# Float32 matmuls in place of three products on split operands, with a ring of eight weight buffers, in a two-layer trunk kernel

## The chip, the cores and the metric

The kernel runs on one core of a Trainium2 chip. The metric is the device time of one execution in microseconds (us); lower is better. The median of the runs is given, and beside it one execution that the hardware profiler recorded instruction by instruction.

## What is computed

The reference is a small decoder trunk on 512 tokens with 1024 features, in float32. It has two layers; each is a half-weighted SwiGLU block, a mixer, and another half-weighted SwiGLU block. The first mixer is retention, the second is sparse attention.

```python
D_MODEL, SEQ, D_FF, DEPTH = 1024, 512, 2816, 2

def swiglu(h, w_in, w_out):
    gate, up = jnp.split(h @ w_in, 2, axis=-1)
    return (jax.nn.silu(gate) * up) @ w_out

def reference(x, ...):
    for layer in range(DEPTH):
        x = x + 0.5 * swiglu(rmsnorm(x, norm_ffn1[layer]), w_ffn1_in[layer], w_ffn1_out[layer])
        h = rmsnorm(x, norm_mix[layer])
        if layer % N_MIXERS == 0:
            x = x + retention(h, ret_w_in[j], ret_w_out[j])
        else:
            x = x + dsa_attention(h, dsa_w_in[j], ...)
        x = x + 0.5 * swiglu(rmsnorm(x, norm_ffn2[layer]), w_ffn2_in[layer], w_ffn2_out[layer])
    return rmsnorm(x, final_norm)
```

Nearly all the arithmetic is in products of the 512 tokens with weight matrices. The attention scores, the top-128 choice of the sparse attention and the retention's recurrence are small beside them.

## The kernel before

**Layout.** Activations lie with features on the 128 partitions and the 512 tokens along the free dimension: `x_res` is the residual stream, eight chunks of 128 x 512. The weights are streamed from memory in units of at most 128 x 2048 float32 (1 MB), each used once. The program has six sublayers in order (`SUBLAYERS`: ffn, ret, ffn, ffn, dsa, ffn); loop variable `s` is the sublayer and `u` the unit. Every engine has its own instruction stream, and semaphores tie them together: SP (SyncE) issues the loads, ACT (ScalarE), DVE (VectorE) and POOL (GpSimd) prepare and finish operands, PE (TensorE) multiplies.

**Split operands.** PE multiplies here in the type `float32r`, which keeps fewer bits of an operand than float32. To come near a float32 product each operand is held as two parts, a rounded high part and the remainder: ACT writes `w_hi` (line 478) from `w_raw`, DVE writes `w_lo` as the difference (L740; POOL does four units of the sparse attention, L438). The activations have the parts `xn_hi` (L482) and `xn_lo` (L746), the gated product of a SwiGLU block `gated_hi` (L495) and `gated_lo` (L777), retention's result `ret_hi`/`ret_lo`, the latents and the attention's output likewise (`latent_*`, `o_*`; DVE L957, L1083). One 128 x 128 block of weights then costs three matmuls, high by high, high by low and low by high, which all accumulate in one bank of PSUM (`product`, L1129 to L1131; `product_by_token`, L1135 to L1137, where the activations are the stationary operand).

**Order of the work.** A SwiGLU sublayer has 22 input steps: each takes one unit, sums eight blocks into one bank for the gate and eight into another for the value (`from_stream`), and then DVE and ACT form silu(gate) times value from them. It then has eight output tiles of 22 blocks each, of which DVE adds each to `x_res` (L782). As soon as a chunk of `x_res` is updated, ACT and DVE write its `xn_hi` and `xn_lo` for the next sublayer, while POOL sums its squares for the norm (L388, L391). The norm's factor is applied after the products, so PE need not wait for it. In retention and in the sparse attention there are also matmuls on plain float32 operands: scores and outputs of retention (L1248, L1258), the indexer's dot products (L1364), logits and results of the attention (L1375, L1421).

**Buffers and waits.** There are two buffers each of `w_raw`, `w_hi` and `w_lo`. A load waits until the split of the unit two before has been made (`w_lo_made`), the split waits until PE has finished the unit two before (`unit_done`), and PE waits for the split. The streams of the SwiGLU sublayers are written as hardware loops.

Of the kernel before, what the change touches and what calls it, by code (L numbers as in the profile page):

```python
# [6 lines left out]

P = 128
# [10 lines left out]
RANK = 256  # L37
# [6 lines left out]

UNIT = 2048
HALF_TILES = FF_TILES // 2
# [6 lines left out]

# [20 lines left out]
FP32, FP32R = mybir.dt.float32, mybir.dt.float32r  # L74
ALU = mybir.AluOpType
ACT = mybir.ActivationFunctionType

# [5 lines left out]

# [4 lines left out]

# [9 lines left out]

# [3 lines left out]

# [6 lines left out]

def build(nc, ctx, x_in, w_ffn_in, w_ffn_out, w_ret_in, w_ret_out, w_dsa, w_dsa_idx,
# [29 lines left out]
    arena = top  # L141

    gated_hi = place("gated_hi", FF_TILES * SEQ, FP32R)
    gated_lo = place("gated_lo", FF_TILES * SEQ, FP32R)
    rot_cos = place("rot_cos", SEQ)
    rot_sin = place("rot_sin", SEQ)
    decay = place("decay", SEQ)

    top = arena
    ret_hi = place("ret_hi", RET_TILES * SEQ, FP32R)  # L150
    ret_lo = place("ret_lo", RET_TILES * SEQ, FP32R)
# [9 lines left out]
    assert top <= arena + 8 * FF_TILES * SEQ  # L161
# [3 lines left out]
    o_hi = nc.alloc_sbuf_tensor_at("o_hi", [P, HEADS * SEQ], FP32R, offset=arena)  # L165
# [4 lines left out]
    o_lo = nc.alloc_sbuf_tensor_at("o_lo", [P, HEADS * SEQ], FP32R, offset=top)  # L170
    latent_hi = [place(f"latent_hi{n}", SEQ, FP32R) for n in range(4)]
    latent_lo = [place(f"latent_lo{n}", SEQ, FP32R) for n in range(4)]
# [20 lines left out]
    def sem(name):  # L193
        return ctx.enter_context(nc.semaphore(name))

# [3 lines left out]
    gate0_hi_made, gate0_lo_made = sem("gate0_hi_made"), sem("gate0_lo_made")  # L200
    x_squared, x_squares_added = sem("x_squared"), sem("x_squares_added")
    decay_loaded, decay_reloaded = sem("decay_loaded"), sem("decay_reloaded")
    raw_loaded = [sem(f"raw_loaded{n}") for n in range(2)]
    w_hi_made, w_lo_made = sem("w_hi_made"), sem("w_lo_made")
# [3 lines left out]
    xn_hi_made, xn_lo_made = sem("xn_hi_made"), sem("xn_lo_made")  # L208
# [10 lines left out]
    gated_hi_made, gated_lo_made = sem("gated_hi_made"), sem("gated_lo_made")  # L219
# [13 lines left out]
    latent_hi_made, latent_lo_made, k_idx_made = (  # L233
        sem("latent_hi_made"), sem("latent_lo_made"), sem("k_idx_made"))
# [8 lines left out]
    o_done, o_hi_made, o_lo_made = sem("o_done"), sem("o_hi_made"), sem("o_lo_made")  # L243
# [5 lines left out]

# [10 lines left out]

    POOL_SPLITS = (DSA_UNITS - DSA_OUT_UNITS - 2, DSA_UNITS - DSA_OUT_UNITS + 2)
# [14 lines left out]

    def unit_size(u):

        for s, kind in enumerate(SUBLAYERS):  # L280
            n = u - FIRST_UNIT[s]
            if n < UNITS_OF[kind]:
                if kind == "ffn" and n >= FFN_IN_UNITS:
                    return OUT_UNIT
                return DSA_SIZES[n] if kind == "dsa" else UNIT

# [31 lines left out]
    def _(sp):  # L318
        def load(u, source, pair=0):

            if u >= 2:
                sp.wait_ge(w_lo_made, u - 1 + 2 * pair)
            sp.dma_start(w_raw[u % 2][:, :source.shape[-1]], source).then_inc(raw_loaded[u % 2], 16)

        for s, kind in enumerate(SUBLAYERS):
            u0 = FIRST_UNIT[s]
            if kind == "ffn":
                f = SUBLAYERS[:s].count("ffn")
                first = 0
                if s == 0:  # L330

                    half = UNIT // 2
                    sp.dma_start(w_raw[0][:, :half], w_ffn_in[0][:, :half]).then_inc(gate0_loaded, 16)
# [4 lines left out]
                    sp.dma_start(w_raw[0][:, half:], w_ffn_in[0][:, half:]).then_inc(raw_loaded[0], 16)  # L338
                    load(1, w_ffn_in[1])
# [3 lines left out]
                    first = 1  # L343
                with sp.Fori(0, FFN_IN_UNITS // 2 - first) as i:
                    for n in range(2):
                        load(u0 + 2 * first + n, w_ffn_in[2 * i + (f * FFN_IN_UNITS + 2 * first + n)], i)
                with sp.Fori(0, FFN_OUT_UNITS // 2) as i:
                    for n in range(2):
                        load(u0 + FFN_IN_UNITS + n, w_ffn_out[2 * i + (f * FFN_OUT_UNITS + n)], i)
            elif kind == "ret":  # L350
                with sp.Fori(0, RET_IN_UNITS // 2) as i:
                    for n in range(2):
                        load(u0 + n, w_ret_in[2 * i + n], i)
                with sp.Fori(0, RET_OUT_UNITS // 2) as i:
                    for n in range(2):
                        load(u0 + RET_IN_UNITS + n, w_ret_out[2 * i + n], i)
# [13 lines left out]
    def _(pool):  # L370
# [9 lines left out]
        def sum_norm_squares(s, chunk_ready):  # L380
# [21 lines left out]
            else:  # L402

                with pool.Fori(0, CHUNKS - int(s == len(SUBLAYERS))) as k:
                    chunk(k)
# [8 lines left out]
        for s, kind in enumerate(SUBLAYERS):  # L414
# [18 lines left out]
            if kind == "dsa":  # L433
                def split_unit(u):
# [19 lines left out]
                for n, b in enumerate(DSA_BLOCKS):  # L454
# [6 lines left out]
                    if n == 0:  # L461
                        split_unit(u0 + POOL_SPLITS[0])
# [1095 lines left out]
```

## Time and profile before

| | before |
|---|---|
| median of 3 runs | 2121.63 us (2121.43 to 2123.03) |
| span of the profiled execution | 2124.3 us |
| busy share: PE, weight loads of PE, DVE, ACT, POOL | 98%, 79%, 45%, 28%, 12% |
| moved by DMA | 188.73 MB, mean 89 GB/s |

The profiled execution's own time is its span, 2.7 us above the median. PE (matmul) and PEld (the load of the stationary operand into the array) are shown as two engines because they overlap. A matmul's duration in the trace reaches from its start to the arrival of its last result, so the durations of consecutive matmuls overlap, and what a matmul costs in a dense stream is the distance from one start to the next. "Idle before" is the time for which an engine did nothing before an instruction, with what released it. PEclk is the share of full clock that was granted to TensorE.

### The profile page before, as it was taken

The numbers are of one execution on the slowest core, as the hardware profiler recorded it, in microseconds if no ns is written. First come the engines' busy times: TensorE is split into PE (matmuls) and PEld (weight loads), VectorE is DVE, ScalarE is ACT, GpSimd is POOL, SyncE is SP. The second block draws the span as 40 slices with busy tenths as digits, with TensorE's granted clock in tenths as the row PEclk, the third lists the DMA queues.
The fourth block names the chain that finished last, engine by engine and source line by source line (L and its number), as shares of the span: only waits on it lengthen the run. The fifth ranks groups of instructions, "written<-read, shape, count | busy, mean of one in ns | idle before, by whom it ended". The sixth has DMA issues, their size and how long they took to land.

```text
span 2124.3 us, 23288 instructions
## 1 busy us (share of the span) xinstructions
PE 2075.9 (98%) x9138; PEld 1679.5 (79%) x9138; DVE 960.4 (45%) x1173; ACT 592.6 (28%) x705; POOL 245.0 (12%) x155
## 2 busy tenths in 40 slices
PE   7999999999999999999999999999988899999997
PEld 5888888777877887888888788888866778888886
DVE  5444434433533444444434444443369754444322
ACT  4222222232222312222222222222155423222210
POOL 3000022111010231000022000002212050000121
PEclk9999999999999999999999999999989999999998
DMA  4222222222222222222223222222221022222221
GB/s 174 99 99 99 75 95 95 95 80 86 79 75 90 80 99 80 99 99 99 72 93 112 99 98 88 91 80 95 86 90 41 21 80 91 90 96 93 82 95 67
DMA packets 30962, 188.73 MB, mean 89 GB/s; under 512 B 3584, under 2 KB 3584, under 8 KB 14656
## 3 DMA queue, kind: packets, MB, share of 16 engines
q1 hardware_dynamic: 30672, 187.25, 25.3%
q0 software_dynamic: 240, 0.79, 0.1%
q8 instruction: 35, 0.57, 0.1%
q14 instruction: 15, 0.12, 0.0%
HBM read 185.92 MB, written 2.10 MB: 89 GB/s over the span
## 4 chain that ended last, share of the span: by engine, by line
PE 94%; DVE 3%; issue 1%; ACT 1%; DMA 0%; POOL 0%; POOLq 0%; DVEq 0%; SPq 0%; ACTq 0%
PE bank L1129 28%; PE bank L1130 28%; PE bank L1131 28%; PE bank L1135 2%; PE bank L1137 2%; PE bank L1136 2%; PE bank L1258 2%; DVE xn_lo L746 1%; PE bank L1248 1%; PE bank L1375 1%; PE bank L1364 1%; DVE w_lo L740 0%; PE bank L1412 0%; PE bank L1421 0%; DVE temp L1078 0%
## 5 line engine op out<-in xcount | busy, mean ns | idle before, releaser
L1129 PE MATMUL bank<-xn_hi,w_hi 128*128 128x512 f32 x1672 | 659.9, 395 | 17.2 <-DVE xn_lo L746 17.1
L1130 PE MATMUL bank<-xn_lo,w_hi 128*128 128x512 f32 x1672 | 653.5, 391 | 0.0
L1131 PE MATMUL bank<-xn_hi,w_lo 128*128 128x512 f32 x1672 | 653.0, 391 | 0.0
L478 ACT ACTIVATE w_hi<-w_raw 128x2048 fp32r<-128x2048 f32 (+2 forms) x195 | 335.7, 1721 | 1034.7 <-PE bank L1131 987.9
L740 DVE TENSOR_TENSOR w_lo<-w_raw,w_hi 128x2048 fp32r<-128x2048 f32 (+2 forms) x191 | 406.1, 2126 | 286.0 <-ACT w_hi L478 285.9
L1129 PEld LDWEIGHTS bank<-xn_hi,w_hi 128*128 128x128 f32 x1672 | 314.9, 188 | 89.8 <-DVE xn_lo L746 13.0
L1130 PEld LDWEIGHTS bank<-xn_lo,w_hi 128*128 128x128 f32 x1672 | 315.2, 189 | 67.0 <-issue 2.2
L1131 PEld LDWEIGHTS bank<-xn_hi,w_lo 128*128 128x128 f32 x1672 | 315.1, 188 | 66.9
L1129 PE MATMUL bank<-gated_hi,w_hi 128*128 128x512 f32 x704 | 279.1, 396 | 0.0
L1130 PE MATMUL bank<-gated_lo,w_hi 128*128 128x512 f32 x704 | 279.1, 396 | 0.0
L1131 PE MATMUL bank<-gated_hi,w_lo 128*128 128x512 f32 x704 | 279.1, 396 | 0.0
L766 DVE TENSOR_TENSOR temp<-bank,r_norm 128x512 f32<-128x512 f32 x88 | 60.9, 691 | 396.1 <-PE bank L1131 370.8
L388 POOL TENSOR_TENSOR square<-x_res 128x512 f32 (+1 forms) x51 | 54.7, 1072 | 1465.3 <-DVE x_res L782 1459.9
L1131 PEld LDWEIGHTS bank<-gated_hi,w_lo 128*128 128x128 f32 x704 | 132.6, 188 | 32.3
L1130 PEld LDWEIGHTS bank<-gated_lo,w_hi 128*128 128x128 f32 x704 | 132.6, 188 | 32.3
L1129 PEld LDWEIGHTS bank<-gated_hi,w_hi 128*128 128x128 f32 x704 | 132.6, 188 | 32.3
L391 POOL TENSOR_TENSOR square_sum<-square_sum,square 128x512 f32<-128x512 f32 x51 | 132.2, 2592 | 4.0
L782 DVE SCALAR_TENSOR_TENSOR x_res<-bank,x_res 128x512 f32 (+1 forms) x48 | 33.1, 690 | 211.5 <-PE bank L1131 211.5
L495 ACT ACTIVATE gated_hi<-temp 128x512 f32 (+1 forms) x88 | 55.6, 632 | 215.8 <-DVE temp L774 215.8
L777 DVE TENSOR_TENSOR gated_lo<-temp,gated_hi 128x512 f32 (+1 forms) x88 | 60.9, 692 | 78.2 <-ACT gated_hi L495 78.2
L746 DVE SCALAR_TENSOR_TENSOR xn_lo<-x_res,gains,xn_hi 128x512 fp32r<-128x512 f32 (+1 forms) x48 | 80.2, 1683 | 3.4 <-ACT xn_hi L482 3.4
L1135 PE MATMUL bank<-w_hi,xn_hi 128*128 128x512 f32 (+1 forms) x192 | 68.1, 355 | 0.0
(154 smaller groups left out, 1597.6 us busy)
## 6 DMA issues: line engine op xcount, KB each, us to landing
w_raw<-w_ffn_in SPq DMA_DIRECT2D x87, 1024.0 KB, 4.8
w_raw<-w_ffn_out SPq DMA_DIRECT2D x64, 704.0 KB, 4.0
w_raw<-w_ret_in SPq DMA_DIRECT2D x24, 1024.0 KB, 4.8
w_raw<-w_ret_out SPq DMA_DIRECT2D x8, 1024.0 KB, 4.8
w_raw<-w_dsa SPq DMA_DIRECT2D x8, 1024.0 KB, 4.7
x_res<-x_in SPq DMA_DIRECT2D x4, 512.0 KB, 7.0
out<-x_res SPq DMA_DIRECT2D x8, 256.0 KB, 2.2
w_raw<-w_ffn_in SPq DMA_DIRECT2D x2, 512.0 KB, 6.8
```

The source lines that it names most:

```text
L388: nc.gpsimd.tensor_tensor(square[:, :], cols(x_res, k), cols(x_res, k), ALU.mult)\
L391: nc.gpsimd.tensor_tensor(square_sum[:, :], square_sum[:, :], square[:, :], ALU.add)\
L478: nc.scalar.activation(w_hi[u % 2][:, :size], w_raw[u % 2][:, :size], copy)\
L495: nc.scalar.activation(cols(hi, index), gate, copy).then_inc(gated_hi_made, 1)
L740: nc.vector.tensor_tensor(w_lo[u % 2][:, :size], w_raw[u % 2][:, :size], w_hi[u % 2][:, :size].bitcast(FP32), ALU.subtract)\
L746: nc.vector.scalar_tensor_tensor(cols(xn_lo, k), cols(x_res, k), gain(norm, k), cols(xn_hi, k).bitcast(FP32), ALU.mult, ALU.subtract)\
L766: nc.vector.tensor_tensor(cols(temp, 2 * slot), gate[:, :], r_norm[:, :], ALU.mult)
L777: nc.vector.tensor_tensor(cols(lo, index), gate, cols(hi, index).bitcast(FP32), ALU.subtract).then_inc(gated_lo_made, 1)
L1129: mm(to, w_hi[slot][:, at:at + width], hi, start=start, stop=False)
L1130: mm(to, w_hi[slot][:, at:at + width], lo, start=False, stop=False)
L1131: return mm(to, w_lo[slot][:, at:at + width], hi, start=False, stop=stop)
L1135: mm(to, hi, w_hi[slot][:, at:at + width], start=start, stop=False)
```

## The change

Every product becomes one matmul on float32 operands. There is no splitting: the buffers `w_hi`, `w_lo`, `xn_lo`, `gated_lo` and their like are gone, with the instructions that wrote them. The weights are read by PE straight from a ring of eight buffers (`ring`), and the load of unit u waits only until PE has finished unit u - 8. The hardware loops are written out. The order of the products, the banks they go to, and all work outside the products stay as they were.

The diff shows, in this order, the buffers, SP's load, PE's product, one of POOL's splits in the sparse attention, and DVE's part of a SwiGLU step.

```diff
-    xn_hi = place("xn_hi", CHUNKS * SEQ, FP32R)
-    xn_lo = place("xn_lo", CHUNKS * SEQ, FP32R)
-    w_raw = [place(f"w_raw{n}", UNIT) for n in range(2)]
-    w_hi = [place(f"w_hi{n}", UNIT, FP32R) for n in range(2)]
-    w_lo = [place(f"w_lo{n}", UNIT, FP32R) for n in range(2)]
+    xn = place("xn", CHUNKS * SEQ)
+    ring = [place(f"ring{n}", UNIT) for n in range(RING)]
...
-            if u >= 2:
-                sp.wait_ge(w_lo_made, u - 1 + 2 * pair)
-            sp.dma_start(w_raw[u % 2][:, :source.shape[-1]], source).then_inc(raw_loaded[u % 2], 16)
+            if u >= RING:
+                sp.wait_ge(unit_done, u - RING + 1)
+            sp.dma_start(ring[u % RING][:, :source.shape[-1]], source).then_inc(loaded[u % RING], 16)
...
-        def product(to, slot, at, hi, lo, start, stop, width=P):
-
-            mm(to, w_hi[slot][:, at:at + width], hi, start=start, stop=False)
-            mm(to, w_hi[slot][:, at:at + width], lo, start=False, stop=False)
-            return mm(to, w_lo[slot][:, at:at + width], hi, start=False, stop=stop)
+        def product(to, u, at, moving, start, stop, width=P):
+            return mm(to, ring[u % RING][:, at:at + width], moving, start=start, stop=stop)
...
-                    pool.wait_ge(w_hi_made, u + 1)
-                    pool.wait_ge(w_lo_made, u)
-                    nc.gpsimd.tensor_tensor(w_lo[u % 2][:, :], w_raw[u % 2][:, :],
-                                            w_hi[u % 2][:, :].bitcast(FP32), ALU.subtract)\
-                        .then_inc(w_lo_made, 1)
...
-            gate = cols(temp, 2 * slot)
             dve.wait_ge(silu_done, count)
-            nc.vector.tensor_tensor(gate, gate, cols(temp, 2 * slot + 1), ALU.mult)\
-                .then_inc(gated_done, 1)
-            dve.wait_ge(gated_hi_made, count)
-            nc.vector.tensor_tensor(cols(lo, index), gate, cols(hi, index).bitcast(FP32),
-                                    ALU.subtract).then_inc(gated_lo_made, 1)
+            nc.vector.tensor_tensor(cols(gated, index), cols(temp, 2 * slot), cols(temp, 2 * slot + 1),
+                                    ALU.mult).then_inc(gated_done, 1)
```

On PE, the middle of the first unit of the program read as follows before: three matmuls for each block of weights, then the four one-column matmuls that sum the squares (L1152). The numbers behind `w_hi` and `w_lo` name the buffer.

```order
L1129 MATMUL bank<-xn_hi,w_hi_54 128x512
L1130 MATMUL bank<-xn_lo,w_hi_54 128x512
L1131 MATMUL bank<-xn_hi,w_lo_56 128x512
L1152 MATMUL bank<-ones,square_sum 128x1 x4
L1129 MATMUL bank<-xn_hi,w_hi_55 128x512
L1130 MATMUL bank<-xn_lo,w_hi_55 128x512
L1131 MATMUL bank<-xn_hi,w_lo_57 128x512
```

Of the changed kernel the same place, up to the third unit; `x16` is sixteen in a row, the whole of a unit:

```order
L882 MATMUL bank<-xn,ring_51 128x512 x16
L899 MATMUL bank<-ones,square_sum 128x1 x4
L882 MATMUL bank<-xn,ring_52 128x512 x8
L906 MATMUL bank<-diagonal,ones 128x512
L882 MATMUL bank<-xn,ring_52 128x512 x8
L882 MATMUL bank<-xn,ring_53 128x512 x16
```

A block of weights that took three rows takes one, and what stands between the units is where it was.

On POOL, in the sparse attention, the four splits of weight units stood between the masks of the indexer's scores (L458) and the sums for the next norm (L383):

```order
L445 TENSOR_TENSOR r_col_109<-mean_sq_108,minus_half 128x4
L448 MEMSET select_bias 128x128
L450 AFFINE_SELECT select_bias<-select_bias 128x128
L458 AFFINE_SELECT idx_scores<-idx_scores 128x128
L438 TENSOR_TENSOR w_lo_56<-w_raw_52,w_hi_54 128x2048
L458 AFFINE_SELECT idx_scores<-idx_scores 128x128 x2
L438 TENSOR_TENSOR w_lo_57<-w_raw_53,w_hi_55 128x2048
L438 TENSOR_TENSOR w_lo_56<-w_raw_52,w_hi_54 128x2048
L438 TENSOR_TENSOR w_lo_57<-w_raw_53,w_hi_55 128x2048
L383 MEMSET square_sum 128x512
```

In the changed kernel they are gone and nothing takes their place:

```order
L380 TENSOR_TENSOR r_col_103<-mean_sq_102,minus_half 128x4
L383 MEMSET select_bias 128x128
L385 AFFINE_SELECT select_bias<-select_bias 128x128
L393 AFFINE_SELECT idx_scores<-idx_scores 128x128 x3
L327 MEMSET square_sum 128x512
```

## Rows read from the trace of the kernel before

**Rows 1.** The page's first line, and engines' shares of the chain that ended last.

```profile
span 2124.3 us, 23288 instructions
...
PE 94%; DVE 3%; issue 1%; ACT 1%; DMA 0%; POOL 0%; POOLq 0%; DVEq 0%; SPq 0%; ACTq 0%
```

**Rows 2.** Groups of matmuls by form: xcount | busy us, mean ns | idle before, releasers.

```profile
L1129 PE MATMUL bank<-xn_hi,w_hi 128*128 128x512 f32 x1664 | 656.8, 395 | 17.2 <-DVE xn_lo L746 17.1 <-DVE w_lo L794 0.2
...
L1129 PE MATMUL bank<-gated_hi,w_hi 128*128 128x512 f32 x704 | 279.1, 396 | 0.0
...
L1129 PE MATMUL bank<-ret_hi,w_hi 128*128 128x512 f32 x128 | 50.7, 396 | 0.0
...
L1135 PE MATMUL bank<-w_hi,xn_hi 128*128 128x512 f32 x128 | 49.8, 389 | 0.0
...
L1129 PE MATMUL bank<-o_hi,w_hi 128*128 128x512 f32 x64 | 25.5, 398 | 0.0
...
L1135 PE MATMUL bank<-w_hi,xn_hi 128*128 128x256 f32 x64 | 18.3, 287 | 0.0
...
L1129 PE MATMUL bank<-latent_hi,w_hi 128*128 128x512 f32 x40 | 16.6, 414 | 0.8 <-DVE latent_lo L957 0.8
```

**Rows 3.** Timeline of PE, input steps: first and last of 56 consecutive matmuls.

```profile
1394.69 0.39 PE L1130 MATMUL bank<-xn_lo,w_hi 128*128 128x512 f32 x1
...
1407.16 0.39 PE L1131 MATMUL bank<-xn_hi,w_lo 128*128 128x512 f32 x1
```

**Rows 4.** Timeline of PE, output tile: first and last of 89 consecutive matmuls.

```profile
1407.39 0.40 PE L1129 MATMUL bank<-gated_hi,w_hi 128*128 128x512 f32 x1
...
1428.00 0.40 PE L1130 MATMUL bank<-gated_lo,w_hi 128*128 128x512 f32 x1
```

**Rows 5.** Timeline of PE, retention head: plain float32 matmuls, then split ones again.

```profile
429.49 4.48 PE L1248 MATMUL bank<-q_rot,k_rot 128*128 128x512 f32 x16
433.80 8.80 PE L1258 MATMUL bank<-scores,v_tok 128*128 128x512 f32 x32
442.36 0.48 PE L1129 MATMUL bank<-xn_hi,w_hi 128*128 128x512 f32 x1
```

**Rows 6.** Line L1258 by itself: its weight loads, ns min/median/max.

```profile
L1258 PEld LDWEIGHTS bank<-scores,v_tok x128: 190/190/192, 433.7 to 682.7; 128*128 128x128 f32 x128
```

**Rows 7.** Waits of PE in total (us, times, longest), and one at a sublayer's start.

```profile
PE bank L1129 <- DVE xn_lo L746: 17.1, 10, 9.2
...
387.18 0.50 PE L1129 MATMUL bank<-xn_hi,w_hi 128*128 128x512 f32 x1 [1.31 <-DVE xn_lo L746]
```

**Rows 8.** Windows: length, PE, PEld, DVE, ACT, POOL busy, PEclk, DMA share, GB/s.

```profile
388.70:392.10 3.40, 3.40 (x11) 2.72 (x11) 1.04 (x5) 0.00 (x0) 1.02 (x1) 0.51 0.29 120
...
1581.60:1592.80 11.20, 11.18 (x16) 3.99 (x16) 10.92 (x34) 4.46 (x8) 0.29 (x1) 0.50 0.23 91
...
1646.30:1651.60 5.30, 5.16 (x19) 4.51 (x20) 5.30 (x18) 1.74 (x6) 0.00 (x0) 0.50 0.57 198
433.80:442.30 8.50, 8.50 (x33) 5.32 (x32) 2.68 (x3) 1.90 (x4) 2.41 (x2) 1.00 0.36 125
```

**Rows 9.** Timeline of DVE and of POOL in the sparse attention.

```profile
1558.16 1.14 DVE L950 TENSOR_SCALAR latents<-latents,r_col 128x256 f32<-128x256 f32 x4 [1.75 <-POOL r_col L445]
...
1575.22 5.43 DVE L950 TENSOR_SCALAR latents<-latents,r_col 128x256 f32<-128x256 f32 x4
...
1642.78 3.49 DVE L1078 TENSOR_SCALAR temp<-temp,row_inv 128x256 f32<-128x256 f32 x1
```

**Rows 10.** POOL at the same two places.

```profile
1576.00 4.50 POOL L438 TENSOR_TENSOR w_lo<-w_raw,w_hi 128x2048 fp32r<-128x2048 f32 x1 [0.26 <-ACT w_hi L478]
...
1641.15 4.51 POOL L438 TENSOR_TENSOR w_lo<-w_raw,w_hi 128x2048 fp32r<-128x2048 f32 x1 [15.63 <-ACT w_hi L478]
```

**Rows 11.** DMA issues: KB each, median us from issue to landing; and the first window.

```profile
w_raw<-w_ffn_in SPq DMA_DIRECT2D x87, 1024.0 KB, 4.8
...
0.00:13.00 13.00, 3.81 (x8) 2.33 (x9) 6.37 (x5) 7.83 (x12) 6.97 (x13) 1.00 0.84 298
```

More of the change, by code:

```diff
@@ L45 @@
 UNIT = 2048
+RING = 8
 HALF_TILES = FF_TILES // 2
@@ L147, in build @@
     decay = place("decay", SEQ)
+    arena = top
+    gated = place("gated", FF_TILES * SEQ)
     top = arena
-    ret_hi = place("ret_hi", RET_TILES * SEQ, FP32R)
-    ret_lo = place("ret_lo", RET_TILES * SEQ, FP32R)
+    ret_gated = place("ret_gated", RET_TILES * SEQ)
     q_rot = place("q_rot", 2 * SEQ)
@@ L169, in build @@
     latents = nc.alloc_sbuf_tensor_at("latents", [P, 2 * BLOCKS * RANK], FP32, offset=v_at)
-    o_lo = nc.alloc_sbuf_tensor_at("o_lo", [P, HEADS * SEQ], FP32R, offset=top)
-    latent_hi = [place(f"latent_hi{n}", SEQ, FP32R) for n in range(4)]
-    latent_lo = [place(f"latent_lo{n}", SEQ, FP32R) for n in range(4)]
+    latent_t = [place(f"latent_t{n}", SEQ) for n in range(4)]
     k_idx = place("k_idx", SEQ)
@@ L337, in _ @@
                             .then_inc(x_loaded[k // 2], 16)
-                    sp.dma_start(w_raw[0][:, half:], w_ffn_in[0][:, half:]).then_inc(raw_loaded[0], 16)
-                    load(1, w_ffn_in[1])
+                    sp.dma_start(ring[0][:, half:], w_ffn_in[0][:, half:]).then_inc(loaded[0], 16)
+                    for n in range(1, RING):
+                        load(n, w_ffn_in[n])
                     sp.dma_start(rot_cos[:, :], rotary_in[0]).then_inc(rotary_loaded, 16)
@@ L342, in _ @@
                     sp.dma_start(decay[:, :], decay_in[0]).then_inc(decay_loaded, 16)
[L343 to L349, printed above, removed]
-            elif kind == "ret":
[L351 to L356, printed above, removed]
+                    first = RING
+                for n in range(first, FFN_IN_UNITS):
+                    load(u0 + n, w_ffn_in[f * FFN_IN_UNITS + n])
+                for n in range(FFN_OUT_UNITS):
+                    load(u0 + FFN_IN_UNITS + n, w_ffn_out[f * FFN_OUT_UNITS + n])
+            elif kind == "ret":
+                for n in range(RET_IN_UNITS):
+                    load(u0 + n, w_ret_in[n])
+                for n in range(RET_OUT_UNITS):
+                    load(u0 + RET_IN_UNITS + n, w_ret_out[n])
             else:
@@ L402, in sum_norm_squares @@
             else:
-                with pool.Fori(0, CHUNKS - int(s == len(SUBLAYERS))) as k:
+                for k in range(CHUNKS - int(s == len(SUBLAYERS))):
                     chunk(k)
@@ L512, in _ @@
                 act.wait_ge(x_loaded[k // 2], 16)
-            stream_hi(0, k)
-        act.wait_ge(raw_loaded[0], 16)
-        nc.scalar.activation(w_hi[0][:, half:], w_raw[0][:, half:], copy).then_inc(w_hi_made, 1)
+            stream(0, k)
         for k in range(POOL_CHUNKS, CHUNKS):
@@ L524, in _ @@
             if kind == "ffn":
[L525 to L549 removed]
+                copy_broadcast(("norm", s), r_norm)
+                for step in range(FF_TILES):
+                    silu_gate(tile0 + step + 1, step % 2)
+                if not last:
+                    for d in range(CHUNKS):
+                        residual(s, d)
             elif kind == "ret":
@@ L1190, in _ @@
-                in_pair(0, 0)
-                with pe.Fori(0, FFN_IN_UNITS // 2 - 1) as i:
-                    in_pair(1, i)
-                def out_tile(d, n, pair):
+                for step in range(FF_TILES):
+                    n, u = step % 2, u0 + step
+                    late = int(s == 0)
+                    if step == 0 and s == 0:
+                        pe.wait_ge(gate0_loaded, 16)
+                    else:
+                        wait_unit(u)
+                    if step >= 2:
+                        pe.wait_ge(temp_filled, tile0 + step - 1)
+                    from_stream(bank[2 * n], u, 0, CHUNKS * s if step == 0 else None)
+                    if step == 0 and not late:
+                        sum_over_features(norm)
+                    if step == 1 and late:
+                        broadcast(norm)
+                    if step == 0 and s == 0:
+                        wait_unit(0)
+                    from_stream(bank[2 * n + 1], u, CHUNKS).then_inc(unit_done, 1)
+                    if step == 0:
+                        (sum_over_features if late else broadcast)(norm)
@@ L1202, in out_tile @@
                             if d == 0:
[L1203 to L1205 removed]
+                                pe.wait_ge(gated_done, tile0 + k + 1)
+                            done = product(bank[4 + d % 2][:, :], u, kk * P, cols(gated, k), k == 0,
+                                           k == FF_TILES - 1)
                         done.then_inc(unit_done, 1)
[L1208 to L1212 removed]
             elif kind == "ret":
```

390 lines of the change are left out of this document (91 added, 299 removed).

## Prediction

> **What bounds the kernel now.** I read four views. First the chain of work that ended last: 94% of the span goes through PE [rows 1], so the time is PE's, and what matters of any other engine is only where it makes PE wait. Second the groups of matmuls by form, for how many products there are [rows 2]. Third PE's timeline in dense stretches, because durations overlap there and only the distance from start to start is a cost. In an input step of a SwiGLU sublayer 56 matmuls start in 12.47 us from first to last, 0.2267 us each [rows 3]; in an output tile 89 start in 20.61 us, 0.2342 us each [rows 4]. A block of weights takes three of them: 0.680 or 0.703 us. Why the second kind is 3% slower I don't know; the groups on `gated`, `ret`, `o` and `latent` have the longer durations, and I take 0.703 for all of these. Fourth the waits: PE's longest in total is 17.1 us on `xn_lo`, 9.2 of it the start of the program [rows 7].
>
> **The products, which decide.** Counts [rows 2], each standing for a product of three: 1664 + 128 on `xn`, and by the code 8 more with 72 weight columns, 1800 at 0.680 = 1224 us. 704 + 128 + 64 + 40, and by the code 16 more by token on the latents, 952 at 0.703 = 669 us. 64 products are 256 columns wide; I estimate them at a bit over half of 0.680, 0.36 each, 23 us. Together 1916 us, 90% of the span.
>
> What one float32 product of this shape costs, this trace already shows, since retention and the attention use plain float32. Such a matmul leaves two records: the code issues 64 matmuls at L1258 in four heads, 16 in one, and the timeline has x32 in one head [rows 5]. From 433.80 to the next product at 442.36 these 16 matmuls, four each of 512, 384, 256 and 128 columns, take 8.56 us for 5120 columns, 0.856 us for 512. The eight at L1248, two of each width, take 4.31 us for 2560 columns, 0.862 us for 512. I take 0.86, in two halves of 0.43. So one matmul costs more than the three it replaces: 0.86 against 0.68 or 0.70. The float32 type moves four columns' worth of time for each column, split operands three, and the 5 to 9% that the split matmuls lose to their short spacing does not make up for that. New sum: (1800 + 952) x 0.86 = 2367 us, and 64 x 0.43 = 27 us, together 2394 us. **The products grow by 478 us.** With 0.856 it is 467, with 0.862 it is 483.
>
> **What the removed work gives back.** The splits of weights and activations on ACT and DVE lie beside PE and are worth nothing except where PE waits for them. These places are few.
> - Start of the program: the first matmul waits to 9.2 us for `xn_lo`, and later ones of that unit 3 to 4 us more [rows 7]. Without the splits PE needs only the first load of weights, the first chunk of x and one ACT copy: I estimate about 1 us earlier and no later waits, less about 1 us because more of the first products fall in the time at half clock. Gain 4.5 us.
> - Start of each of the four later SwiGLU and retention sublayers that follow on an output tile: PE waits 1.31 to 1.5 us for the last `xn_lo`, which stands on DVE behind a split of weights [rows 7]. In the new kernel the last chunk of `xn` needs DVE's update and one ACT copy, and PE has seven products, 6 us, before it asks for it. Gain 5.8 us. After three of these waits the granted clock was at half for 3.4 us, once as in [rows 8], which costs about 1.7 us each; without the wait I expect none. Gain 5 us.
> - Sparse attention: four scalings of `latents` on DVE take 1.14 us at one place and 5.43 us at another [rows 9]; the second lies over a POOL split of 4.50 us [rows 10]. The same again at 1642.78: 3.49 us for an instruction of some 0.35, under a POOL split of 4.51. PE stands behind both, and each is followed by a stretch at half clock. The new kernel has no POOL split. Gain 4.3 + 3.1 us, and some 5 us of clock, latent parts and `o_lo` on the chain; less 1 to 2 us as the projections begin in float32 at half clock. In all 12 us.
> - The ring of eight and the unrolled loops: nothing. A 1 MB load lands in 4.8 us [rows 11], and a unit of 16 products lasts 10.9 us now and 13.8 us then. What hides the load is PE's own work, and with eight buffers there is far more of it than needed; were the cover gone, a unit would cost 4.8 us of wait. No wait of PE on SP is among those that I saw. The seven loads at the start are issued behind those of x.
>
> Sum: 2124.3 + 478 - 4.5 - 5.8 - 5 - 12 = 2575 us as a span. Matmuls that were float32 already, the sums of squares, the broadcasts and the final norm are as before. The profiled execution was 2.7 us above the median of the runs, so I predict **2572 us**, 21% slower. Bounds: 0.856 and 0.862 us per product give -11 and +5; the gains, 27 us, may be 12 or 40 us. The likeliest case reaches from 2548 to 2595.
>
> **Rivals.**
> - *Float32 matmuls do not hold the full clock.* For it: in the indexer's dot products, float32 on 64 rows, PE was busy for 11.18 of 11.20 us and the granted clock stayed at 0.50 throughout [rows 8]. Against it: in retention 8.5 us of nothing but float32 on 128 rows ran at 1.00 [rows 8], after 4.3 us of the same, in every head; and from 1646.3 to 1651.6 PE had only float32 work, began at 0.50, and the clock went to full after it. The products are of the kind on 128 rows. If the whole kernel stayed at 1.2 GHz, a product would be 1.71 us and the time 2572 + 2394, near 4970 us; if a tenth of it did, 2810. It decides from the first stretch after a wait in which the clock does not come back. Chance 4%.
> - *Faster: a long stream of float32 products costs 0.43 each, not 0.86.* The mechanism would be that the two records of one matmul overlap in a longer stream, with only the first on the path. Then 2752 x 0.43 + 64 x 0.22 = 1197 us of products; the time is 2124 - 1916 + 1197 - 27, near 1378 us, and the loads, 188 MB at the 298 GB/s of the first window [rows 11], 630 us, would not bound it. This is what the halved rate alone would give. It turns faster than before at a product under 0.70 us. Against it are both stretches of [rows 5], of 8 and 16 matmuls end to end. Chance 2%.
> - *The weight loads into the array add to the product.* A float32 matmul makes two of 190 ns each [rows 6]. Exposed, they would give 0.86 + 0.38 = 1.24 us and near 3600 us. In [rows 5] they are all there and the pace is 0.86, so they are hidden. The half-exposed form, new waits of some 10 ns for each record as on the split matmuls, gives 2752 x 0.02 = 55 us, 2627 us. Chance 4%.
> - *The seven early loads delay x.* They are 7 MB; at 298 GB/s that is 24 us on a start that waits for x, 2596 us. SP issues x first, and I expect at most a few us. Chance 2%, and it lies at the edge of the range.
> - *No change in time* needs a product at 0.70 us by some other way; I see none. 1%.
>
> **How the numbers follow.** The likeliest case has 87%. The range 2548 to 2600 takes in its bounds and the late x. A measurement of this kernel can tell 0.2% from no change. Faster has the 2% of the second rival, same 1%, slower all the rest.
>
> **What the profile will show.** Twice 2752 records of 512-wide float32 matmuls (some 5500), starts 0.43 us apart, in place of 8256; PEclk at full but for the start, the dot products and the end. An input step lasts 13.8 us and an output tile 18.9 us; a SwiGLU sublayer some 455 us. PE still above 95% busy, PEld near half, DVE and ACT below 30%. No wait of PE at the starts of sublayers; DVE's second group of `latents` at 1.1 us. The prediction is wrong if the starts are not 0.43 apart in the long streams, or if the clock is at half in them.

## The result, and the profile after

Four runs of the changed kernel have a median of 2567.7 us (2567.2 to 2568.1), against 2122.3 us for the kernel before on the same chip: a ratio of 1.210 [1.208, 1.212], 21% slower. The forecast was 2572.

The page of the changed kernel: its first line, busy time and share of each engine with its instructions, and the shares of the chain that ended last. They answer to [rows 1].

```profile
span 2565.7 us, 14623 instructions
...
PE 2536.0 (99%) x6322; PEld 1168.0 (46%) x6322; DVE 401.6 (16%) x816; ACT 206.5 (8%) x404; POOL 155.8 (6%) x151
...
PE 97%; DVE 1%; issue 1%; ACT 0%; DMA 0%; POOL 0%; DVEq 0%; POOLq 0%; SPq 0%; ACTq 0%
```

The change leaves 8,665 fewer instructions, more than halves the busy time of DVE and cuts that of ACT to a third, and the span is 441 us longer: little of that work stood in PE's way (31 us, by the table below). The groups of matmuls by form, which answer to [rows 2] (xcount | busy us, mean ns | idle before):

```profile
L882 PE MATMUL bank<-xn,ring 128*128 128x512 f32 x3328 | 1435.1, 593 | 8.4 <-ACT xn L404 8.4
L882 PE MATMUL bank<-gated,ring 128*128 128x512 f32 x1408 | 604.9, 592 | 0.0
L885 PE MATMUL bank<-ring,xn 128*128 128x512 f32 x256 | 110.5, 592 | 0.0
L882 PE MATMUL bank<-ret_gated,ring 128*128 128x512 f32 x256 | 110.0, 592 | 0.0
L882 PE MATMUL bank<-o_heads,ring 128*128 128x512 f32 x128 | 55.1, 592 | 0.0
```

Where [rows 2] had 1664, 704, 128, 128 and 64 in each of three lines, there is now twice that number in one line: every float32 matmul leaves two records. The mean of 593 ns is no cost. It overlaps with its neighbours, as the 0.39 us of [rows 3] did. The cost is in PE's timeline, over the output stage of the first SwiGLU sublayer and the start of the next one (start us, us, xcount):

```profile
313.95 151.23 PE L882 MATMUL bank<-gated,ring 128*128 128x512 f32 x352
465.01 7.03 PE L882 MATMUL bank<-xn,ring 128*128 128x512 f32 x16
471.88 0.95 PE L899 MATMUL bank<-ones,square_sum 128*128 128x1 f32 x8
```

352 records from 313.95 to 465.01 are 0.429 us each, 0.858 for a product; an output tile takes 18.9 us. The second row is the start of a sublayer, the place of the 1.31 us wait of [rows 7], and it has no wait.

The account, by the starts of the stages in both timelines:

| stage | before, us | after, us | change | products alone | rest |
|---|---|---|---|---|---|
| first matmul | 9.19 | 8.38 | -0.8 | 0 | -0.8 |
| SwiGLU 1 | 371.8 | 456.6 | +84.9 | +89.9 | -5.0 |
| retention | 415.6 | 500.0 | +84.5 | +88.2 | -3.7 |
| SwiGLU 2 | 368.1 | 455.0 | +86.9 | +89.9 | -3.0 |
| SwiGLU 3 | 366.5 | 455.0 | +88.5 | +89.9 | -1.4 |
| sparse attention | 207.6 | 220.4 | +12.9 | +24.6 | -11.7 |
| SwiGLU 4 and the end | 385.7 | 470.4 | +84.7 | +89.9 | -5.2 |
| span | 2124.3 | 2565.7 | +441.4 | +472.4 | -31 |

"Products alone" is their number times (0.858 - 0.680) or (0.858 - 0.703). A SwiGLU sublayer has 352 products on `xn` and 176 on `gated`, so 352 x 0.178 + 176 x 0.155 = 89.9. In the sparse attention the 64 products of 256 columns are counted with 0.431 - 0.360 us each.

The granted clock of the changed kernel is at half in three stretches only: to 11.6 us, from 1929.9 to 1943.6 (it begins 10 us into the indexer's dot products and ends 5 us behind them), and from 2554.5 to the end. In windows (columns as in [rows 8]) of a long stretch and of the dot products:

```profile
20.00:300.00 280.00, 280.00 (x660) 124.52 (x659) 40.76 (x65) 14.50 (x22) 1.50 (x2) 1.00 0.24 84
...
1930.00:1940.00 10.00, 10.00 (x19) 3.89 (x18) 9.76 (x29) 4.07 (x7) 0.29 (x1) 0.50 0.00 0
```

### The profile page after: what moved, and what is told of

Read it like the earlier page. It is cut to its first block, busy times and chain, and to the rows that moved or that the text cites. A ratio compares the mean times of both kernels' runs of the same rounds, so it can differ in the third digit from the quotient of the medians.

```text
span 2565.7 us, 14623 instructions
## 1 busy us (share of the span) xinstructions
PE 2536.0 (99%) x6322; PEld 1168.0 (46%) x6322; DVE 401.6 (16%) x816; ACT 206.5 (8%) x404; POOL 155.8 (6%) x151
## 4 chain that ended last, share of the span: by engine, by line
PE 97%; DVE 1%; issue 1%; ACT 0%; DMA 0%; POOL 0%; DVEq 0%; POOLq 0%; SPq 0%; ACTq 0%
PE bank L882 87%; PE bank L885 6%; PE bank L993 1%; PE bank L983 1%; PE bank L1103 0%; PE bank L1146 0%; PE bank L1092 0%; PE bank L1137 0%; DVE idx_scores L746 0%; PE bank L899 0%; PE bank L906 0%; DMA x_res<-x_in 0%; DVE x_res L870 0%; DVE idx_scores L796 0%; DVE temp L843 0%
## 5 line engine op out<-in xcount | busy, mean ns | idle before, releaser
L882 PE MATMUL bank<-xn,ring 128*128 128x512 f32 x3344 | 1442.1, 593 | 8.4 <-ACT xn L404 8.4
L882 PEld LDWEIGHTS bank<-xn,ring 128*128 128x128 f32 x3344 | 634.2, 190 | 802.7 <-issue 801.3
L882 PE MATMUL bank<-gated,ring 128*128 128x512 f32 x1408 | 604.9, 592 | 0.0
L882 PEld LDWEIGHTS bank<-gated,ring 128*128 128x128 f32 x1408 | 267.5, 190 | 336.7 <-issue 335.8
L608 DVE TENSOR_TENSOR temp<-bank,r_norm 128x512 f32<-128x512 f32 x88 | 60.9, 692 | 944.0 <-PE bank L882 919.3
L885 PE MATMUL bank<-ring,xn 128*128 128x512 f32 (+1 forms) x384 | 139.1, 521 | 0.0
L882 PE MATMUL bank<-ret_gated,ring 128*128 128x512 f32 x256 | 110.0, 592 | 0.0
L885 PEld LDWEIGHTS bank<-ring,xn 128*128 128x128 f32 x384 | 72.7, 190 | 65.3 <-issue 62.2
L615 DVE TENSOR_TENSOR gated<-temp 128x512 f32<-128x512 f32 x88 | 60.9, 692 | 61.3 <-ACT temp L415 61.3
L335 POOL TENSOR_TENSOR square_sum<-square_sum,square 128x512 f32<-128x512 f32 x51 | 64.8, 1271 | 4.0
L609 DVE TENSOR_TENSOR temp<-bank,r_norm 128x512 f32<-128x512 f32 x88 | 59.9, 681 | 0.0
L688 DVE TENSOR_TENSOR temp<-bank,r_norm 128x512 f32<-128x512 f32 x16 | 11.1, 692 | 113.9 <-PE bank L882 113.9
```

Of the source, the lines that this page charges most:

```text
L335: nc.gpsimd.tensor_tensor(square_sum[:, :], square_sum[:, :], square[:, :], ALU.add)\
L608: nc.vector.tensor_tensor(cols(temp, 2 * slot), gate[:, :], r_norm[:, :], ALU.mult)
L609: nc.vector.tensor_tensor(cols(temp, 2 * slot + 1), value[:, :], factor[:, :], ALU.mult)\
L615: nc.vector.tensor_tensor(cols(gated, index), cols(temp, 2 * slot), cols(temp, 2 * slot + 1), ALU.mult).then_inc(gated_done, 1)
L882: return mm(to, ring[u % RING][:, at:at + width], moving, start=start, stop=stop)
L885: return mm(to, stationary, ring[u % RING][:, at:at + width], start=start, stop=stop)
```

## Experiments

Ratios are to the kernel before, measured in the same session. Five runs ask what a product costs and whether each other part of the change is worth what the forecast gave it (A). The other seven take up what the change dissolved in the kernel before: waits on splits, and the odd 3% between two kinds of products (B, C).

### A. What the change costs, part by part

**Half the columns.** The changed kernel, with the moving operand of most products cut to 256 columns, and the weight loads as they were.

```
-            return mm(to, ring[u % RING][:, at:at + width], moving, start=start, stop=stop)
+            n = SEQ if start else SEQ // 2
+            return mm(to[:, :n], ring[u % RING][:, at:at + width], moving[:, :n], start=start, stop=stop)
```

> The changed kernel, with every product that has the weights as the stationary operand run on 256 of its 512 columns, but for the first of each sum (277 of 2608), so half of the tokens get wrong sums: its time counts, not its output. If a float32 product is paid by its columns alone, 2331 products fall from 0.858 to 0.429 us and the time falls by 1000 us to about 1568 us, with starts 0.215 us apart. If the two weight loads of 0.19 us or a fixed cost for each record come into it, starts stay at 0.227 us or more as for the split matmuls, and the time is 1624 us or more.

Measured: 1574.0 us, ratio 0.742 [0.740, 0.743]. PE's timeline of this kernel, three units of weights and what follows them:

```profile
330.74 23.44 PE L883 MATMUL bank<-xn,ring 128*128 128x512 f32 x96
354.02 27.63 PE L886 MATMUL bank<-ring,xn 128*128 128x512 f32 x64
```

In the first row one product in eight has 512 columns: 12 records at 0.429 and 84 at 0.216 make 23.29 us, and 354.02 - 330.74 is 23.28. The second row kept its 512 columns and takes 0.429 each. So the price goes with the columns and with next to nothing fixed: a product of half the columns costs 0.432 us, 3 ns over half of 0.858, although each record still has a weight load of 190 ns before it, and the loads stay hidden even with 0.216 us between records. The rival of exposed weight loads falls. By the four passes that the Trainium skill gives for true float32 ("FP8 and Floating Point Precision", TensorE Precision Notes), the price should scale in just this way; this run agrees. That the reduced type makes one pass is the forecast's reading of that section of the Trainium skill, which says only that it cuts its operands to the array's own format. The trace agrees with the reading: a split matmul leaves one record, and its 0.2267 us are near the 0.2145 of a quarter of 0.858.

**Two of three.** The kernel before, without its matmul on the low half of the activations, so that its product costs two starts; all splits stay.

```
-            mm(to, w_hi[slot][:, at:at + width], lo, start=False, stop=False)
...
-            mm(to, hi, w_lo[slot][:, at:at + width], start=False, stop=False)
-            return mm(to, lo, w_hi[slot][:, at:at + width], start=False, stop=stop)
+            return mm(to, hi, w_lo[slot][:, at:at + width], start=False, stop=stop)
```

> The kernel before, with the matmul on the low part of the activations left out of every product; all splitting is still done. If the split matmuls alone are the path and each costs its distance from start to start, a third of 1916 us goes: 639 us less, 1483 us. If the splits on ACT and DVE or the two buffers of weights come through, the time stays above 1520 us and PE waits for w_lo.

Measured: 1547.7 us, ratio 0.729 [0.728, 0.731], 65 us over what the count of matmuls gave. The pace did not change: twelve starts from 299.74 to 302.23 are 0.226 apart. The surplus is in PE's waits (us in total, times, longest):

```profile
PE bank L1129 <- DVE xn_lo L746: 23.9, 12, 9.7
PE bank L1410 <- DVE temp L1078: 21.2, 13, 9.9
PE bank L1129 <- DVE w_lo L740: 13.0, 4, 4.1
PE bank L1129 <- DVE ret_lo L906: 6.4, 1, 6.4
```

The third row is new: the split of a unit of weights, 2.29 us on DVE, is late for the second unit of the second, third and fourth retention head, and PE stands still for 4.13 us each time. All gaps of PE over 0.3 us come to 78 us, against 38 before. And the granted clock is at half in 14 stretches, 102 us in all, against 6 and 55 us before (the start apart), mostly just behind these waits; if PE were bound in all of the 47 us more, that would be 23 us. 40 + 23 is nearly all of the 65. The price of a matmul in the forecast held, and a statement beside it did not: the splits are free under three matmuls for each product, and no longer under two.

**A ring of two.** The changed kernel with two buffers of weights, as before.

```
-RING = 8
+RING = 2
```

> The changed kernel with a ring of two buffers in place of eight. If PE's own work of 9.4 to 13.7 us for each unit hides a load of 4.9 us, nothing changes: 2567 us within 3. If the ring of eight was what kept PE fed, PE waits for DMA at units; 1 us at each of the 194 units would be 190 us.

Measured: 2566.9 us, ratio 1.209 [1.207, 1.211], as with eight. A unit gives PE 13.7 us of work and its load lands in 4.9 us.

**Loops written out.** The kernel before with its loops unrolled, and nothing else (its 23,288 instructions become 21,116).

> The kernel before, with its hardware loops written out as in the changed kernel and nothing else. If loops cost PE nothing, 2121 us within 3. If the registers, branches and waits of the loops cost something on PE, up to 10 us less; if fetching the longer code costs, more.

Measured: 2123.0 us, ratio 0.9997 [0.999, 1.001]. Nothing, as the forecast had it.

**POOL's work put back.** The changed kernel with four spare subtractions of 128x2048 on POOL, tied to the steps at which the kernel before had its splits (a ring of six makes room for them; the run above shows that its size is worth nothing).

```
+                def spare_work():
+                    pool.wait_ge(spare_done, spare_count[0])
+                    nc.gpsimd.tensor_tensor(spare[:, :], spare[:, :], spare_in[:, :],
+                                            ALU.subtract).then_inc(spare_done, 1)
...
+                    if n == 0:
+                        spare_work()
+                for at in (0, 4, 10):
+                    pool.wait_ge(exp_done, at + 1)
+                    spare_work()
```

> The changed kernel (ring of six, to make room) with four subtractions of 128 x 2048 on POOL in the sparse attention, on spare buffers that nobody reads or waits for. If POOL's work is what stretched DVE's scaling of the latents from 1.14 to 5.43 us before, it does so again: that group takes over 4 us and the time rises by 4 to 12 us, to 2572 to 2580. If the stretch had another cause (a wait for the load or for the split itself), the time stays within 1 us of 2567.7.

Measured: 2586.2 us, ratio 1.219 [1.217, 1.221], 18.5 us slower than the changed kernel. The timelines of DVE and of POOL in this run:

```profile
1923.96 5.43 DVE L749 TENSOR_SCALAR latents<-latents,r_col 128x256 f32<-128x256 f32 x4
...
1986.97 4.43 DVE L858 TENSOR_SCALAR temp<-temp,row_inv 128x128 f32<-128x128 f32 x1
1991.71 0.29 DVE L858 TENSOR_SCALAR temp<-temp,row_inv 128x128 f32<-128x128 f32 x1
```

```profile
1924.45 4.53 POOL L384 TENSOR_TENSOR spare<-spare,spare_in 128x2048 f32<-128x2048 f32 x1
...
1986.82 4.50 POOL L384 TENSOR_TENSOR spare<-spare,spare_in 128x2048 f32<-128x2048 f32 x1 [35.73 <-ACT temp L552]
```

In the changed kernel, with POOL idle, the four scalings take 1.19 us (its timeline of DVE):

```profile
1925.23 1.19 DVE L734 TENSOR_SCALAR latents<-latents,r_col 128x256 f32<-128x256 f32 x4
```

With one POOL subtraction beside them they take 5.43 again, the very number of [rows 9]. The scaling at 1986.97 began 0.15 us after POOL's and ended at 1991.40, 0.08 us after POOL's end at 1991.32; the next one, with POOL idle, takes 0.29. PE stands behind it:

```profile
1986.07 0.38 PE L1118 MATMUL bank<-k_heads,q_heads 128*128 128x128 f32 x2
1991.54 0.45 PE L1152 MATMUL bank<-identity,temp 128*128 128x128 f32 x1 [5.09 <-DVE temp L858]
```

So the mechanism of the forecast is shown: a scaling on DVE stands still while POOL subtracts. The Trainium skill has it as one port pair which GpSimd and certain kinds of DVE instruction lock for a whole instruction, the loser fully blocked ("SBUF — State Buffer", SBUF: two separate sides); this trace agrees for the scaling. The size was off because all four subtractions here met a scaling that PE waits for (PE stands still for 4.8, 5.1, 3.5 and 5.5 us behind them, and the granted clock is at half for 34 us of the sparse attention, against 14 in the changed kernel); in the kernel before two of its four did [rows 10].

### B. The waits which the change removed, taken out of the kernel before

**Low half first.** At the end of each sublayer DVE makes `xn_lo` for the next one before it splits the next unit of weights, in place of after it.

```
                     update(s, d, d % 2, 1.0)
+                    stream_lo(s + 1, d)
                     if d % 2 == 1:
                         split_unit(u + 2)
-                    stream_lo(s + 1, d)
```

and the same on ACT and in the other sublayers.

> The kernel before, with xn_hi and xn_lo of an output tile made ahead of the split of the second next weight unit on ACT and DVE, instead of behind it. If the waits of 1.31 to 1.5 us at four sublayers' starts are due to that order, they go, and with them the stretches at half clock: 11 us less, 2110 to 2113. If DVE is late there anyway, the time stays.

Measured: 2113.2 us, ratio 0.995 [0.994, 0.997], 9 us less. PE's wait in this run, where [rows 7] had 17.1 us in 10 waits:

```profile
PE bank L1129 <- DVE xn_lo L746: 12.2, 6, 9.4
```

The three stretches of 3.4 us at half clock behind the starts of sublayers are gone as well. The forecast gave 5.8 + 5 us for these two together.

The order was not all that made `xn_lo` late. DVE's and POOL's timelines of the kernel before, at the wait of [rows 7]:

```profile
383.15 2.29 DVE L740 TENSOR_TENSOR w_lo<-w_raw,w_hi 128x2048 fp32r<-128x2048 f32 x1 [1.32 <-ACT w_hi L478]
383.23 3.35 POOL L391 TENSOR_TENSOR square_sum<-square_sum,square 128x512 f32<-128x512 f32 x1
385.36 1.76 DVE L746 SCALAR_TENSOR_TENSOR xn_lo<-x_res,gains,xn_hi 128x512 fp32r<-128x512 f32 x1
```

POOL's sum takes 1.27 us in the changed kernel and 3.35 here, where it began under DVE's split; `xn_lo`, begun under POOL's sum, takes 1.76 us, and 1.07 at this place with the low half first. So the two engines hold each other up, in both directions. I estimate the part of this in the wait of 1.31 us at 0.7 us, the difference of 1.76 and 1.07. The run with the low half first changes the order and this overlap at once, and none separates them.

**No split on POOL.** All four splits of the sparse attention move to DVE.

```
-                    if n == 0:
-                        split_unit(u0 + POOL_SPLITS[0])
-                for u in range(u0 + POOL_SPLITS[0] + 1, u0 + POOL_SPLITS[1]):
-                    split_unit(u)
```

(and the four calls at the same steps on DVE).

> The kernel before, with the four weight splits of POOL in the sparse attention made by DVE at about the same places. If POOL's work stretched DVE's instructions, DVE's own 2.3 us for each are the smaller price: the latents take 1.14 us again and the time falls by 5 to 10 us, 2112 to 2117. If DVE is the fuller engine there, the time rises by up to 7 us.

Measured: 2121.3 us, ratio 0.9993 [0.998, 1.000]: no gain. The scalings of `latents` are at 1.19 us again, but each split costs DVE 2.28 us, and PE waits longer behind one of them (this kernel's timelines of DVE and PE; the kernel before waits 1.26 us at this place):

```profile
1623.40 2.28 DVE L736 TENSOR_TENSOR w_lo<-w_raw,w_hi 128x2048 fp32r<-128x2048 f32 x1
...
1629.86 0.45 PE L1413 MATMUL bank<-identity,temp 128*128 128x128 f32 x1 [2.82 <-DVE temp L1077]
```

The middle two splits had lain on POOL beside DVE's search for the largest scores, which they don't hold up. The second of the four on POOL in the kernel before, a step of the search inside it, and one behind it with POOL idle:

```profile
1609.66 4.64 POOL L438 TENSOR_TENSOR w_lo<-w_raw,w_hi 128x2048 fp32r<-128x2048 f32 x1 [7.30 <-ACT w_hi L478]
...
1612.70 0.56 DVE L969 MAX8 best<-idx_scores 128x8 f32<-128x384 f32 x1
...
1616.45 0.56 DVE L969 MAX8 best<-idx_scores 128x8 f32<-128x384 f32 x1
```

The fourth, at 1641.15 [rows 10], holds the scaling but not the search beside it (DVE's timeline, before and inside that split):

```profile
1639.39 0.69 DVE L969 MAX8 best<-idx_scores 128x8 f32<-128x512 f32 x1
...
1641.39 0.69 DVE L969 MAX8 best<-idx_scores 128x8 f32<-128x512 f32 x1
```

**Two on DVE, two on POOL.** Only the first and the fourth move, those which met a scaling.

```
-                    if n == 0:
-                        split_unit(u0 + POOL_SPLITS[0])
-                for u in range(u0 + POOL_SPLITS[0] + 1, u0 + POOL_SPLITS[1]):
+                for u in range(u0 + POOL_SPLITS[0] + 1, u0 + POOL_SPLITS[1] - 1):
```

> The kernel before, with the first and the fourth of POOL's weight splits made by DVE, the fourth late in the attention's steps, and the two in the middle, which lie beside DVE's search for the largest scores, left to POOL. If POOL's work hurts only where DVE has its scalings by a column (5.43 and 3.49 us), and DVE's splits cost 2.3 us where it is full (the first) and nothing where it waits (the fourth), the time falls by 2 + 3 us and some clock, 5 to 8 us: 2114 to 2117. If the gain of one wait only moves to the next, as with all four moved, it stays at 2122.

Measured: 2117.8 us, ratio 0.998 [0.997, 0.999], 5 us less, 1 us above the range that was expected.

### C. The 3% between two kinds of products

The forecast left open why products on `gated`, `ret` and `o` take 0.703 us and those on `xn` 0.680. Operands in one arena of SBUF are the slow ones, so the next runs move tensors and change nothing else.

**The arena at low addresses**, x, weights and the small tensors above it.

```
-    x_res = place("x_res", CHUNKS * SEQ)
-    xn_hi = place("xn_hi", CHUNKS * SEQ, FP32R)
...
+    top = max(tops + [top])
+    x_res = place("x_res", CHUNKS * SEQ)
+    xn_hi = place("xn_hi", CHUNKS * SEQ, FP32R)
```

> The kernel before, with the tiles of the arena (gated, ret, latents, o) at the low addresses of SBUF and x_res, xn, the weights and the rest above them; no instruction differs. Split matmuls start 0.227 us apart where the moving operand is xn and 0.234 where it is in the arena. If the place in SBUF makes the difference, the two change sides: the 2808 matmuls of 936 products on the arena gain 0.0075 each, 21 us, the 4992 of 1664 products on xn lose as much, 37 us, and the time is some 16 us more, 2138. If it goes with the shape of the stage, 2122 and the same two paces.

Measured: 2101.3 us, ratio 0.990 [0.988, 0.991]. The sides did not swap: both kinds are fast. First and last of 73 consecutive matmuls in an output tile of this kernel:

```profile
1393.55 0.39 PE L1134 MATMUL bank<-gated_hi,w_lo 128*128 128x512 f32 x1
...
1409.87 0.39 PE L1134 MATMUL bank<-gated_hi,w_lo 128*128 128x512 f32 x1
```

16.32 us for 72 starts, 0.2267 each, where [rows 4] had 0.2342. `xn` keeps the 0.2267 of [rows 3] (68 matmuls of an input step start from 129.75 to 144.94). 952 products of three at 7.5 ns a matmul are 21 us, the whole gain.

**x at the top**, which lowers everything else by 16 KB.

```
-    x_res = place("x_res", CHUNKS * SEQ)
...
+    x_res = place("x_res", CHUNKS * SEQ)
```

> The kernel before, with x_res moved from the lowest address of SBUF to behind the arena, so that everything else moves down by 16 KB. By the program's own addresses the arena then starts at 113.5 KB instead of 129.5 KB of a partition, and gated_hi of tiles 0 to 6 lies below 128 KB, the rest of it and all of gated_lo above, the weights far below. If 128 KB is the border that makes the 0.234 us, the two matmuls on gated_hi of the first seven blocks of each output tile start 0.227 us apart and all others 0.234: about 3 us less in all. If the distance to the weights makes it, or anything gradual, no such step stands at the seventh block.

Measured: 2123.8 us in one run, the kernel before having 2123.0. All of `gated` is at 0.234 as before, from its first block on. The border at 128 KB falls.

**The weights at the top**, above the arena.

```
-    w_hi = [place(f"w_hi{n}", UNIT, FP32R) for n in range(2)]
-    w_lo = [place(f"w_lo{n}", UNIT, FP32R) for n in range(2)]
...
+    w_hi = [place(f"w_hi{n}", UNIT, FP32R) for n in range(2)]
+    w_lo = [place(f"w_lo{n}", UNIT, FP32R) for n in range(2)]
```

> The kernel before, with w_hi and w_lo moved behind the arena, the top of SBUF, and the arena 32 KB lower, all else at its place. If only matmuls are slow whose moving operand lies above 128 KB and whose weights lie below, none is slow now: 0.227 us everywhere, 20 us less, 2102. If a moving operand above 128 KB is slow by itself, gated_lo and the last third of gated_hi keep 0.234 us; if the distance counts, xn against the weights at the top becomes the slow pair, 35 us more.

Measured: 2134.6 us in one run, 12 us more: the 35 us that were forecast for `xn` as the slow pair, less the 21 us gained on the arena, would be 14. Now the sides have swapped. PE's timeline of this kernel, first and last of 72 in an output tile, then of 71 in an input step:

```profile
299.71 0.39 PE L1132 MATMUL bank<-gated_hi,w_lo 128*128 128x512 f32 x1
...
315.81 0.39 PE L1131 MATMUL bank<-gated_lo,w_hi 128*128 128x512 f32 x1
...
1393.52 0.39 PE L1130 MATMUL bank<-xn_hi,w_hi 128*128 128x512 f32 x1
...
1409.85 0.39 PE L1131 MATMUL bank<-xn_lo,w_hi 128*128 128x512 f32 x1
```

71 starts in 16.10 us are 0.2268; 70 starts in 16.33 us are 0.2333. What fits all four layouts is where the two operands begin in a partition, taken modulo 64 bytes. Worked out from the order and sizes of the placements: before, `xn` and the weights begin at multiples of 64, and the arena 116,128 bytes behind the start of `x_res`, 32 more than a multiple of 64, since the small tensors ahead of it take 416 bytes. With x at the top that is unchanged; with the arena low all begin at multiples of 64, and all are fast; with the weights at the top both they and the arena are 32 off, and fast together, while `xn` at a multiple of 64 is slow against them. So equal offsets are fast and unequal ones slow. This was read off these layouts afterwards, and no run shifted a single tensor by 32 bytes, which would be the direct test. Nor is the 64 shown: every slow pair here lies the same 416 bytes apart modulo 512, so 128, 256 or 512 bytes fit as well. Float32 matmuls show nothing of it: in the changed kernel products on `xn`, `gated`, `ret_gated` and `o_heads` have one mean, 592 or 593 ns, and one pace.

**All three together**: the arena low, the low half first, two splits on DVE.

> The kernel before with three edits together: the arena at the low addresses, xn_hi and xn_lo ahead of the weight split at a sublayer's end, and two of POOL's splits on DVE. If the gains add up: 21 + 9 + 5 us, 2087 us. If they take the same time away twice, between 2090 and 2101 us.

Measured: 2087.8 us (2087.6 to 2088.3), ratio 0.983 [0.982, 0.985], 35 us under the kernel before and 480 under the changed one. The gains add up: 21 + 9 + 5.

## Why the prediction was right, point by point

- **What a float32 product costs.** Forecast 0.86 from matmuls which the kernel before already had, measured 0.858 in the long streams; the products together grew by 472 us where 478 was written. This term alone decides the sign, and half_cols shows that it is a price by column.
- **The 3% kind.** The numbers 0.680 and 0.703 held for the kernel before. For their cause I had nothing; it is a matter of placement, and 21 us of the kernel before were to be had by it. Against a well placed kernel, with all products at 0.680, the products would have grown by 494 us. The forecast also put 5 to 9% of the split matmuls' pace down to their short spacing. The runs do not bear that reason out: float32 records of 256 columns start 0.216 us apart, closer still, and lose next to nothing.
- **Start of the program.** Forecast -4.5, measured -0.8 on the first matmul and -5.0 in the rest of the first sublayer, together -5.8: mis-sized by 1.3 us.
- **Starts of the later sublayers.** Forecast -5.8 and -5 for the clock; the rest column has -3.7, -3.0, -1.4 and -5.2, together -13.3. PE's four waits there are of 1.27 to 1.31 us, 5.2 in all, where 1.31 to 1.5 was read, and three stretches at half clock are 5.1. Another 2.0 lie behind the last product on `gated`, where the forecast had nothing: from its last start to the end the kernel before takes 17.8 us and the changed one 15.8. That leaves 1 us. The kernel with the low half first, which removes the waits and the stretches, gets 9 us.
- **Sparse attention.** Forecast -12, measured -11.7. Of its two causes, POOL's hold on DVE is shown by putting POOL's work back. That simply moving the splits away would return it is refuted in its broad form (no_pool, nothing) and true in the narrow one (mixed, 5 us). That the sum came out within 0.3 us does not show its terms: from before to after PE's gaps over 0.3 us fell from 18.1 to 9.4 us there and the time at half clock from 27.3 to 13.7, and no run takes apart what is left beside POOL's hold.
- **Ring and unrolling.** Forecast nothing, and both were measured alone: nothing.
- **The clock.** PE on float32 products held the full clock in all the long streams, so the first rival falls; the exception named for the dot products came as it was named, 10.00 us busy of 10.00 at 0.50. Why the clock falls under these, on 64 rows, and not under products on 128 rows, no run here asks.
- **Cover.** "The splits lie beside PE and are worth nothing except where PE waits for them" is right for this change, and narrow: two_of_three cost 65 us more than its matmuls as soon as a product was a third cheaper.
- **The signs to look for.** 5504 records, starts of 0.429, an output tile of 18.9 us, a SwiGLU sublayer of 455.0, PE 99%, PEld 46%, DVE 16%, ACT 8%: all as written, and `latents` at 1.19 us. An input step takes 13.7.

The forecast of the span, 2575, is 9.3 us over the 2565.7 measured: 5.5 of it on the products (0.858 for 0.86) and 3.7 on the gains. 4.7 of the 9.3 cancel in the step from span to median: I took 2.7 us off, and the median lies 2.0 us above this profiled span. That cancelling is luck; without it the forecast would have been 9 us off, still well inside its range.

## What to carry to other kernels

Price an operation that replaces another in starts per product, read from a stream of the same form that the kernel already has, before anything is said of the work it saves: here 0.858 us stood against 0.680, and halved work on DVE and ACT could not matter on a PE that was busy for 98% of the span. Work on another engine is free only under the cover that it has now, so a faster product needs a new look at everything that lay beside the slow one. And where two groups of the same shape differ by a few per cent, look at where their operands are placed before taking it as given.

## What the runs showed of the hardware that was not expected

- Matmuls on split operands start 0.2267 us apart or 0.2343 us, by placement in SBUF: over four layouts by whether both operands begin at the same offset modulo 64 bytes (argued from the layouts, not tested alone; 128, 256 and 512 fit as well). Float32 matmuls do not show it.
- A float32 matmul of 256 columns starts its records 0.216 us apart, each with a weight load of 190 ns, closer than the 0.2267 of split matmuls with 512 columns. So a weight load of that length can be hidden at a closer pace than theirs, and what sets theirs is open.
- A scaling of 128x128 on DVE takes 4.43 us in place of 0.29 beside a subtraction on POOL; MAX8 beside one takes its usual 0.69 (0.56 for 384 columns).
- Subtractions and sums with two tensors in SBUF hold each other up: POOL's sum of 128x512 takes 3.35 us in place of 1.27 where it begins under DVE's split of weights.
